# Stores of augmented rows on SP's queue, and first branch inputs read beside the last forgetting head

## The diff under test

The stores of the augmented rows and of their ones go from GpSimd's queue to SP's, the default of `P.dma`. The branch inputs of the first 512 tokens, and a second copy of `w_br_a`, are read near the end of the long interleaved run into places that head 6's q and k have left, and not into `yti` after the run. The third branch of the first group gets a PSUM bank of its own. `ALONE` goes from 16 to 6, `LAST` from 44 to 48, and the two buffers of up weights are taken, and first read, after the first group's `br_stage`.

```diff
@@ ones_out
-                P.dma(augsc[:, 0, 3 + j, :]..., o4, reads=[r_onesr], writes=[ra_[-1]],
-                      eng="pool")
+                P.dma(augsc[:, 0, 3 + j, :]..., o4, reads=[r_onesr], writes=[ra_[-1]])
...
@@ p2_tg
-            P.dma(augsc[:, 0, 0:3, ts_], neg_, reads=[r_negb], writes=[ra_[-1]], eng="pool")
+            P.dma(augsc[:, 0, 0:3, ts_], neg_, reads=[r_negb], writes=[ra_[-1]])
             ra_.append(R())
-            P.dma(augsc[:, 1, 3:6, ts_], pos_, reads=[r_posb], writes=[ra_[-1]], eng="pool")
+            P.dma(augsc[:, 1, 3:6, ts_], pos_, reads=[r_posb], writes=[ra_[-1]])
@@
-    ALONE, LAST = 16, 44
+    ALONE, LAST = 6, 48
+    y0 = {}
+
+    def load_y0():
+        for _ in range(95):
+            yield 1
+        ysc3 = ysc.rearrange("(k p) t -> p k t", p=128)
+        for br, (kind, kb, k0, k1) in enumerate((("a", 78, 0, 2), ("b", 64, 2, 6), ("m", 68, 6, 10))):
+            tl, rr = at1(kb, (k1 - k0) * 512)
+            y0[br] = (tl.rearrange("p (k t) -> p k t", t=512), rr)
+            P.dma(y0[br][0], ysc3[:, k0:k1, 0:512],
+                  reads=[r for (k_, r) in _ry.items() if k_[0] == 0 and k_[1] == kind], writes=[rr])
+        tl, rr = at1(72, 2 * 1024)
+        y0["w"] = (tl.rearrange("p (k c) -> p k c", c=1024), rr)
+        wcast(y0["w"][0], w_bra_d.rearrange("(k p) c -> p k c", p=128), [rr])
+        yield 1
+
     fx = fox_heads(0, 8)
     nf = 8 * 144 - ALONE - LAST
-    run((take(fx, nf), nf), (gt, 768), (mem_attn(), 140), (wprep(), 16), (wbr_early(), 5))
+    run((take(fx, nf), nf), (gt, 768), (mem_attn(), 140), (wprep(), 16), (wbr_early(), 5), (load_y0(), 100))
@@
-    load_y(0)
     wcast(wbr[0], w_bra_d.rearrange("(k p) c -> p k c", p=128), [r_wbr[0]])
@@
-    wu = [at1(64 + 8 * i, 8 * 512) for i in range(2)]
+    wu = []
...
-    load_u(0)
-    load_u(1)
@@ br_stage
-                bk = br % 2
+                bk = br % 2 if tg else (0, 1, 5)[br]
+                wb, r_wb = (y0["w"] if tg == 0 and br == 0 else (wbr[br], r_wbr[br]))
+                yt_, r_yt = (yti[:, k0:k1], r_yti[br]) if tg else y0[br]
                 for kc in range(k0, k1):
-                    MM(banks[bk][:, :], wbr[br][:, kc - k0, ...], yti[:, kc, :], ..., [r_wbr[br], r_yti[br]], [rb[bk]])
+                    MM(banks[bk][:, :], wb[:, kc - k0, ...], yt_[:, kc - k0, :], ..., [r_wb, r_yt], [rb[bk]])
@@ head_d
         for c in br_stage(0):
             yield c
+        wu.extend(at1(64 + 8 * i, 8 * 512) for i in range(2))
+        load_u(0)
+        load_u(1)
         for c in out_stage(0):
             yield 2
```

More of the change, by code:

```diff
@@ L434, in ones_out @@
                 o4 = onesr[0:8, :].unsqueeze(1).to_broadcast([8, 4, 1024])
-                P.dma(augsc[:, 0, 3 + j, :].rearrange("h (a t) -> h a t", a=4), o4, reads=[r_onesr], writes=[ra_[-1]],
-                      eng="pool")
+                P.dma(augsc[:, 0, 3 + j, :].rearrange("h (a t) -> h a t", a=4), o4, reads=[r_onesr], writes=[ra_[-1]])
                 ra_.append(R())
-                P.dma(augsc[:, 1, j, :].rearrange("h (a t) -> h a t", a=4), o4, reads=[r_onesr], writes=[ra_[-1]],
-                      eng="pool")
+                P.dma(augsc[:, 1, j, :].rearrange("h (a t) -> h a t", a=4), o4, reads=[r_onesr], writes=[ra_[-1]])
         def p2_tg(tg):
@@ L1212, in br_stage @@
                 k0, k1 = kr[br]
-                bk = br % 2
+                bk = br % 2 if tg else (0, 1, 5)[br]
+                wb, r_wb = (y0["w"] if tg == 0 and br == 0 else (wbr[br], r_wbr[br]))
+                yt_, r_yt = (yti[:, k0:k1], r_yti[br]) if tg else y0[br]
                 for kc in range(k0, k1):
-                    MM(banks[bk][:, :], wbr[br][:, kc - k0, c * 128:(c + 1) * 128], yti[:, kc, :], kc == k0, kc == k1 - 1,
-                       [r_wbr[br], r_yti[br]], [rb[bk]])
+                    MM(banks[bk][:, :], wb[:, kc - k0, c * 128:(c + 1) * 128], yt_[:, kc - k0, :], kc == k0, kc == k1 - 1,
+                       [r_wb, r_yt], [rb[bk]])
                 TT("dve", tt_[br][0], banks[bk][:, :], g[:, br * 512:(br + 1) * 512], ALU.mult, [rb[bk], r_gt],
```

## The computation

```python
h = rmsnorm(x, g_mix)
qa, ka, va, qb, kb, vb, fl, qm = split(h @ w_in)           # 4360 columns
# A: three dilated windows, 4 heads each, merged by softmax denominators -> ya (T, 256)
# B: forgetting attention, 8 heads of 64 -> yb (T, 512)
c = cumsum(log_sigmoid(fl + b_f))                           # per head
s = q . k / 8 + c_query - c_key                             # causal, softmax, times v
# M: 4 heads of 128 over 256 memory tokens -> ym (T, 512)
gates = sigmoid(h @ w_gate + b_gate)                        # (T, 3, 1024)
merged = gates[0]*(ya @ w_br_a) + gates[1]*(yb @ w_br_b) + gates[2]*(ym @ w_br_m)
x = x + merged @ w_out
x = x + square(relu(rmsnorm(x, g_mlp) @ w_up)) @ w_down
```

## Where the time went without the edit

| stretch of the span, us | PE busy, us | granted clock, share of full | DMA share |
|---|---|---|---|
| 0 to 310: value projection | 210.91 | 0.85 | 0.56 |
| 880 to 1680: forgetting heads and company | 775.38 | 1.00 | 0.41 |
| 1680 to 1720: start of the merge | 22.11 | 0.72 | 0.85 |
| 1720 to 1815: first merge and output projection | 72.81 | 0.88 | 0.48 |
| 1815 to 2912: MLP and further merges | 1083.67 | 1.00 | 0.49 |

### One profiled run, no edit

How to read it: one execution, slowest core, us unless ns; L and a number is a source line. 1 busy time by engine, 2 the same in 40 slices (tenths; PEclk the granted TensorE clock), 3 DMA queues, 4 the chain that set the end, 5 groups by cost and what they waited for, 6 DMA issues and landing times.

```text
span 2912.8 us, 45013 instructions; the slowest of 8 cores (2878.1 to 2912.8 us)
## 1 busy us (share of the span) xinstructions
PE 2686.5 (92%) x12548; PEld 1211.2 (42%) x12800; DVE 1313.5 (45%) x1729; ACT 1443.7 (50%) x2681; POOL 672.3 (23%) x771
## 2 busy tenths in 40 slices
PE   3768999998979999999999967999999999999998
PEld 1333444343434444444444423444444444444444
DVE  2443666677653654554555633333333333323221
ACT  2443455899978888888888833212121211111120
POOL 2221343333331111111111123222222222221200
PEclk9878789999989999999999978999999999999999
DMA  6572334554663554463342265464546464546253
GB/s 148 155 200 85 65 73 116 132 157 98 155 115 87 105 105 87 93 114 77 76 82 69 59 170 161 137 214 146 205 154 210 141 217 144 210 149 218 98 178 101
DMA packets 205024, 386.55 MB, mean 133 GB/s; under 512 B 82736, under 2 KB 143152, under 8 KB 181904
## 3 DMA queue, kind: packets, MB, share of 16 engines
q1 hardware_dynamic: 150640, 320.95, 34.8%
q0 software_dynamic: 51696, 56.39, 12.1%
q10 hardware_dynamic: 2448, 6.33, 0.9%
HBM read 328.31 MB, written 110.89 MB: 151 GB/s over the span
## 4 chain that ended last, share of the span: by engine, by line
PE 83%; DVE 4%; DMA 4%; ACT 3%; issue 3%; POOL 2%; SPq 0%; ACTq 0%; DVEq 0%; POOLq 0%
PE bank L238 83%; ACT arena L244 3%; POOL arena L247 2%; DVE arena L261 2%; DVE arena L247 1%; DMA arena<-xT 1%; DMA ysc<-arena 1%; DMA arena<-gsc 1%; DMA arena<-wsc_up 1%; DVE arena L264 0%; SPq L59 0%; DVE arena L257 0%; POOL augsc L59 0%; DVE arena L453 0%; DMA qksc<-arena 0%
## 5 line engine op out<-in xcount | busy, mean ns | idle before, releaser
L238 PE MATMUL bank<-arena 128*128 128x512 bf16 (+6 forms) x12200 | 2626.1, 371 | 118.2 <-ACT arena L244 26.1
L238 PEld LDWEIGHTS bank<-arena 128*128 128x128 bf16 (+2 forms) x12444 | 1179.3, 99 | 1530.0 <-issue 330.6
L244 ACT ACTIVATE arena<-bank 128x512 bf16<-128x512 f32 (+3 forms) x1958 | 1021.4, 567 | 830.3 <-PE bank L238 808.5
L247 DVE TENSOR_TENSOR arena<-bank,arena 128x512 f32<-128x512 f32 (+2 forms) x528 | 372.8, 712 | 529.2 <-PE bank L238 470.5
L247 POOL TENSOR_TENSOR arena<-arena 128x512 f32<-128x512 f32 (+1 forms) x264 | 358.6, 1358 | 855.4 <-DVE arena L247 486.9
L247 DVE TENSOR_TENSOR arena<-arena 128x512 bf16<-128x512 bf16 (+5 forms) x392 | 210.4, 537 | 485.0 <-ACT arena L244 453.1
L247 POOL TENSOR_TENSOR arena<-arena,cb_sb 128x128 bf16<-128x128 bf16 (+2 forms) x352 | 213.9, 620 | 857.6 <-ACT arena L244 852.1
L244 ACT ACTIVATE arena<-arena 128x512 f32<-128x512 f32 (+3 forms) x352 | 216.3, 626 | 353.5 <-DVE arena L247 260.5
L244 ACT ACTIVATE arena<-bank,gcols 128x512 f32<-128x512 f32 (+2 forms) x364 | 249.8, 686 | 212.2 <-PE bank L238 193.7
L261 DVE RECIPROCAL arena<-bank 64x512 f32<-64x512 f32 (+1 forms) x96 | 322.0, 3355 | 44.6 <-PE bank L238 42.3
L253 DVE TENSOR_SCALAR arena<-arena 128x512 bf16<-128x512 f32 x192 | 83.2, 436 | 315.5 <-ACT arena L244 314.8
(11 more groups left out here) (23 smaller groups left out, 48.7 us busy)
## 6 DMA issues: line engine op xcount, KB each, us to landing
arena<-wsc_up SPq DMA_DIRECT2D x64, 1024.0 KB, 5.1
arena<-wsc_dn SPq DMA_DIRECT2D x64, 1024.0 KB, 5.7
arena<-xT SPq DMA_DIRECT2D x128, 256.0 KB, 8.3
gsc<-arena SPq DMA_DIRECT2D x192, 128.0 KB, 1.9
arena<-gsc SPq DMA_DIRECT2D x64, 384.0 KB, 6.0
arena<-qksc SPq DMA_DIRECT2D x16, 1024.0 KB, 9.4
out<-arena POOLq DMA_DIRECT2D x64, 256.0 KB, 4.9
vsc<-arena SPq DMA_DIRECT2D x32, 480.0 KB, 2.7
```

Source lines behind the costliest of these rows:

```text
L238: P.op("pe", lambda e: e.matmul(out, lhsT=lhsT, rhs=rhs, start=start, stop=stop), reads, writes)
L244: P.op("act", lambda e: e.activation(out=out, in_=in_, func=func, **kw), reads, writes)
L247: P.op(eng, lambda e: e.tensor_tensor(out=out, in0=in0, in1=in1, op=op), reads, writes)
```

## Timing with the edit

New time over old: 0.9912, so faster.

The changed kernel takes 2894.52 us (median of 10 runs) beside 2917.79 us of the kernel before (median of 10 runs): a ratio of 0.9912, 95% interval 0.9886 to 0.9938, so 26 us less, between 18 and 33. The medians are of all runs, the ratio only of those in which no die ran slow. The profiled execution took 2882.7 us.

What follows compares the result with a forecast made beforehand. The prediction took TensorE as the bound outside two stretches where it waits: 24 us off in the value projection plus 12 in the merge make 36 off 2925.7, so 2890 us, 2866 to 2914 at eight in ten.

Steps and rivals of the forecast that it cites:

- GpSimd held by stores that wait: Value projection: GpSimd stands 126.8 us before augmented-row stores waiting for VectorE; on SP's queue its sums can start after ScalarE's squares.
- The size of a step: Value projection: GpSimd's last square sum comes about 3.5 us earlier per step, VectorE's own sums still standing behind the forget path.
- The stores of ones: Value projection: six stores of ones, 0.57 us each, leave GpSimd's queue, giving about 3 us more.
- Six steps gain: Value projection: six steps each gain about 3.5 us, 21 us together, 24 us with the stores of ones.
- its way to a slower time: Stores hold SP's queue, so x loads land late; late up weights cost two waits of about 10 us; time 2945 us.
- All of it reaches the end: Both stretches: the whole 36 us saved lies before stages that TensorE bounds, so it reaches the end.
- The merge: Start of the merge: early branch inputs save about 9 us of waiting, the third bank some 3 us; 12 us together.
- The up weights, read later: Start of the merge: reading the up weights later may lengthen the 4.6 us wait for them.

## Looking back

### Why the prediction was right, and which terms of it were off

The prediction was 2890 us (2866 to 2914), 36 us less than before; measured were 2894.52 us, 26 us less by the ratio of 0.9912. The time and the direction held. The sum behind it held in one half only: it gave 24 us to the projection (in the profiles 9, and 5 of these are lost again behind it) and 12 to the merge (in the profiles 12.7).

**The main cause.** The change itself is worth about 16 us, from two sources of about the same size. Moving the stores of augmented rows to SP's queue alone gave 0.9978 of the time before (6.4 us), the merge's changes alone 0.9977 (6.7 us). In two profiles of one chip without and with the whole change, the means of the spans differ by 16.2 us: 0.4 at the start, 9.1 in the projection, 12.7 between the first forgetting score and the first read of the down weights, and 6.0 lost in the stages between and behind these. In the runs of that chip in which no core had a mean granted clock of 0.97 or lower, the two kernels take 2900.1 and 2883.6 us: 16.5 us. The ratio there (0.9918, 24 us) is larger because 8 of the 11 runs of the kernel before that it compares had cores with a lower clock, against 1 of 7 of the changed kernel.

**The time was met in part by luck.** The forecast took 36 us, more than twice these 16, from 2925.69 us, the median of three runs; the median of ten was 8 us lower. The lower clocks in runs of the kernel before then made the measured difference larger than what the change itself gives.

**GpSimd held by stores that wait: right.** GpSimd stood 126.8 us before stores whose data VectorE had not made (and 43.6 us more in two waits that the profile lists apart), and its square sums behind them came late; on SP's queue the stores no longer stand before the sums. The steps of the projection (one for each group of 512 tokens, from one scan of its forget sums on VectorE to the next) that read nothing large fall from 29.3 to 27.05 us (mean of four: 28.9, 29.4, 29.9, 29.0 to 27.0, 27.2, 26.9, 27.1).

**The size of a step: too large.** The prediction took 3.5 us a step and got 2.25. Freeing GpSimd was not free for VectorE: where GpSimd's adds now run beside the forget path, VectorE's subtraction of 8x512 takes 1.57 us and was 0.68, its cast 1.30 us and was 0.42. From the scan to VectorE's first square sum it takes 6.9 us where it took 5.1 (means of the eight cores; in the first step 6.7 and 4.9). So GpSimd's last sum, 4.1 us nearer to that first square sum, came only 2.3 us nearer to the scan, which is the 2.25 us of the step. The prediction put this cost at nothing; it also read VectorE's first square sum as the last operation of the forget path, so the forget path itself was not in its sum. The stores of ones were sized right: their step fell by 5.2 us (32.9 to 27.7), so 3 more than the others.

**Six steps gain: this is the step that failed.** One of the six got 5.0 us longer (31.2 to 36.2). In that step SP also reads 4 MB of rotation tables, ahead of the group's value stores. With the augmented stores ahead in SP's order, SP stood until VectorE had the rows; the x reads, the tables and the value stores behind them went out later, and ScalarE waited 15.3 us for a value store to free its buffer. With the same stores put behind these reads the step took 28.2 us, with the tables behind the value stores 27.0 us. The prediction had this mechanism as its way to a slower time, but looked for it at the x reads and not at the value stores behind the tables. The x reads had slack: with the stores behind them, the steps that read nothing large took 27.1 us, as with the stores ahead of them (27.05). A wait of an in-order queue was moved from one engine to another, and the second queue had one place without slack.

The Trainium skill, page "DMA: Bandwidth & Descriptors", section "Issuing engines are not separate DMA queues", says that DMAs of all issuing engines run on the same 16 DMA engines, and that starting them from several saves only the time of issue. No run here tests the first part. On the second the runs show more at stake than the time of issue, since an issuer also waits in order: two small stores moved behind ten reads of the same queue changed one step by 8 us, with the same bytes.

**All of it reaches the end: not so.** In the same pair of profiles 5.3 us of the projection's 9.1 are lost before the first forgetting score (539.8 to 545.1 us), and with the stores alone 4.5 us. Some 3 of them lie in a stretch of 20 us behind the last group's scan: TensorE is busy 15.6 us of it and was busy 18.4 (means of eight cores, from 10 to 30 us after the eighth scan). This goes with the stores: the six profiles with them on SP's queue have 14.1 to 15.6 us there, the three with them on GpSimd's 18.0 to 18.4. In the second profile of the changed kernel the chain there waits for the reads of the memory tokens:

```profile
273.61 10.10 DMA arena<-mem
```

In the second profile of the kernel before it waited for the last store of augmented rows, which GpSimd had issued:

```profile
285.96 5.50 DMA augsc<-arena
```

On SP's queue the reads of the memory tokens are issued right behind the last two stores (273.61 and 272.85 us). No run took this wait away, so that it is the cause of these 3 us is read from the chain and not shown; the other 2 us were not located.

**The merge: right in sum.** The prediction took away 9 us of a wait of 14.1 us for the branch inputs, kept 5 us because the gates would come late, and gave 3 us to the third PSUM bank. The stretch fell by 9.9 us with the merge's changes alone and by 12.7 in the whole. With only the early reads of the inputs put back to their old place it rose by 7.4 us: by this stretch they carry most of it, and 5.3 us are left for the rest (third bank, shorter lone stretch, later up weights), which no run took apart. At the end the kernel lost less by it, 3 to 4 us by the means of the spans and by the runs without a low clock. The gates still arrive late (VectorE waits 20.7 us for them, 24.0 before). The up weights, read later, cost little: TensorE's wait for them went from 4.6 to 3.7 us in one pair of profiles and from 3.9 to 5.7 in the other.

**What stays open.** Whether the change makes the lower clock rarer, or whether the runs fell so by chance, is not shown. On one chip 8 of 11 runs of the kernel before had a core with a mean granted clock of 0.97 or lower, 1 of 7 of the changed kernel and 3 of 7 with its early reads put back; on another chip none in 12 of the kernel before. In the first measurement 3 of 7 runs of the changed kernel had one, and of the kernel before only the profiled run is known by core: six of its cores had 0.968 or lower, and its stage from the last scan to the first forgetting score took 5.5 us more than in the second profile. Of the 5.3 us lost in this stage with the stores on SP's queue, 2 were not located.

### What to carry to other kernels

A store that waits for its data stands before everything behind it on its issuer, so moving it to another engine's queue only pays if what it then holds up there has slack in every step, the step with the largest reads included; putting it behind the reads that need no waiting gave the larger gain in the projection (17 us from the first scan to the eighth, where the change had 9), though little of the difference was seen at the end. An engine that is set free can slow its neighbour: GpSimd's adds beside VectorE's small operations took back 1.8 us of each step. A read that only needs a free place can be issued beside the work before it, but count what the next wait behind it still holds: of 18.6 us of wait for the inputs, 7.4 were worth having in their stretch, since the gates came next. A gain in an early stage should be followed to the next stage's first reads before it is counted to the end.

### What the runs showed of the hardware

TensorE's granted clock has a level of 0.81 of full in these traces, beside full speed (2.4 GHz) and half (1.2 GHz), and cores can stay at it for some 150 us while TensorE is busy nearly all the time. In the first profile of the kernel before (the columns are the stretch, its length, busy time and instructions of PE, PEld, DVE, ACT and POOL, granted clock, DMA share, GB/s):

```profile
core 3: us, PE busy (x) PEld busy (x) DVE busy (x) ACT busy (x) POOL busy (x), PEclk, DMA share, GB/s
295.00:410.00 115.00, 113.81 (x459) 48.81 (x458) 71.36 (x94) 55.64 (x99) 46.63 (x25) 0.81 0.31 58
415.00:470.00 55.00, 52.88 (x245) 23.05 (x244) 35.15 (x49) 30.69 (x54) 23.72 (x13) 1.00 0.40 91
...
core 5: us, PE busy (x) PEld busy (x) DVE busy (x) ACT busy (x) POOL busy (x), PEclk, DMA share, GB/s
295.00:410.00 115.00, 108.78 (x508) 48.48 (x509) 76.50 (x101) 60.40 (x105) 51.21 (x27) 0.97 0.35 74
415.00:470.00 55.00, 53.48 (x244) 22.79 (x242) 33.72 (x50) 29.96 (x52) 21.25 (x14) 1.00 0.38 81
```

In stretches of 5 us core 3 has 0.81 in every one from 255 to 410 us but that at 290 us (0.60). Before that, in the projection, both cores went between full and half speed, with a mean of 0.84 and 0.85 from 60 to 265 us. From 295 to 410 us core 3 then did 459 matmuls while core 5 did 508, with TensorE busy 99% and 95% of the time. Cores 0 to 2 had 0.80 or 0.81 from 295 to 405 us, as core 3 did. In the second profile of the same kernel none has it there (0.97 or 0.98 from 265 to 470 us), but cores 4 and 5 have 0.81 in parts of the projection (130 to 145 and 190 to 210 us). A core's mean clock over a whole run falls with such a spell: core 3 has 0.965 in the first profile and 0.975 in the second. What sets it off is not shown. A difference of a few microseconds in such a stage between two single profiles says nothing of the kernels.

VectorE's small operations take longer where GpSimd adds beside them. In the first profile of the kernel before and of the changed kernel, the subtraction of 8x512 takes 0.68 us where GpSimd does nothing and 1.57 us where an add of 128x512 runs beside it, the cast of 8x512 0.42 and 1.30 us.
